# Two heads of a pair: attention products grouped by head instead of alternating, and one group of modulation products moved

**Trace summary.** How to read it: one execution, slowest core, us unless ns; L and a number is a source line. 1 busy time by engine, 2 the same in 40 slices (tenths; PEclk the granted TensorE clock), 3 DMA queues, 4 the chain that set the end, 5 groups by cost and what they waited for, 6 DMA issues and landing times.

```text
span 2132.0 us, 39494 instructions
## 1 busy us (share of the span) xinstructions
PE 1941.9 (91%) x17154; PEld 1657.9 (78%) x17154; DVE 845.0 (40%) x1454; ACT 722.0 (34%) x1237; POOL 35.4 (2%) x52
## 2 busy tenths in 40 slices
PE   6999977667677999999999999999899999999998
PEld 4788644334443788999977799997699998989998
DVE  1133311011010554545435554543754545555454
ACT  3011200000000454435333444433553444554353
POOL 0100000000000000000000000000000000000000
PEclk8999999989988999999999999999999999999999
DMA  9456999999999865645552574465284467333543
GB/s 403 183 233 262 374 427 428 428 428 428 428 428 427 335 244 231 268 171 238 192 208 105 221 276 177 189 236 237 100 326 168 173 255 303 119 119 128 189 149 129
DMA packets 40431, 552.28 MB, mean 259 GB/s; under 512 B 4480, under 2 KB 4864, under 8 KB 4992
## 3 DMA queue, kind: packets, MB, share of 16 engines
q1 hardware_dynamic: 33696, 454.17, 53.5%
q0 software_dynamic: 6624, 96.47, 11.0%
HBM read 549.58 MB, written 1.05 MB: 258 GB/s over the span
## 4 chain that ended last, share of the span: by engine, by line
PE 73%; DMA 19%; DVE 4%; ACT 2%; issue 1%; SPq 0%; DVEq 0%
PE bank L523 47%; DMA ada_ring<-in_moe_side 18%; PE bank L510 5%; PE bank L583 4%; PE bank L799 2%; PE bank L517 2%; PE bank L492 2%; PE bank L559 1%; PE bank L595 1%; PE bank L1039 1%; PE bank L939 1%; DMA ring<-in_ada_head 1%; PE bank L952 1%; ACT work L1433 1%; PE bank L568 1%
## 5 line engine op out<-in xcount | busy, mean ns | idle before, releaser
L523 PE MATMUL bank<-xsq_parts,ring_parts 128*128 128x256 f32 x1664 | 474.0, 285 | 0.0
L523 PEld LDWEIGHTS bank<-xsq_parts,ring_parts 128*128 128x128 f32 x1664 | 322.3, 194 | 0.0
L1183 ACT CAST mixT_parts<-ring 128x1024 fp32r<-128x1024 f32 (+1 forms) x152 | 151.8, 1003 | 190.9 <-PE bank L523 190.9
L523 PE MATMUL bank<-xsq_parts,mixT_parts 128*128 128x256 f32 x704 | 201.9, 287 | 2.8 <-DVE hT_parts L1630 2.8
L523 PE MATMUL bank<-hT_parts,mixT_parts 128*128 128x256 f32 x704 | 200.5, 285 | 0.0
L523 PE MATMUL bank<-xsq_parts,xn_parts 128*128 128x256 f32 x704 | 199.4, 283 | 0.0
L523 PE MATMUL bank<-hT_parts,xn_parts 128*128 128x256 f32 x704 | 199.4, 283 | 0.0
L1836 DVE TENSOR_TENSOR mixT<-mixT,bank 128x128 f32<-128x128 f32 x32 | 9.2, 288 | 342.1 <-ACT mixT L1316 342.1
L523 PEld LDWEIGHTS bank<-xsq_parts,mixT_parts 128*128 128x128 f32 x704 | 136.2, 194 | 4.7 <-issue 4.4
L2129 DVE TENSOR_TENSOR ring_parts<-ring,mixT_parts 128x1024 fp32r<-128x1024 f32 x88 | 107.2, 1225 | 77.2 <-ACT mixT_parts L1183 75.4
L523 PEld LDWEIGHTS bank<-hT_parts,mixT_parts 128*128 128x128 f32 x704 | 136.5, 194 | 0.0
(11 more groups left out here) (348 smaller groups left out, 4049.2 us busy)
## 6 DMA issues: line engine op xcount, KB each, us to landing
ring<-in_moe SPq DMA_DIRECT2D x48, 2048.0 KB, 27.2
ada_ring<-in_moe_side SPq DMA_DIRECT2D x48, 2048.0 KB, 26.0
ada_ring<-in_ada POOLq DMA_DIRECT2D x45, 2048.0 KB, 12.1
ring<-in_gu SPq DMA_DIRECT2D x44, 2048.0 KB, 7.9
ring<-in_down SPq DMA_DIRECT2D x32, 1408.0 KB, 6.1
ring<-in_na SPq DMA_DIRECT2D x12, 2048.0 KB, 9.6
ring<-in_out SPq DMA_DIRECT2D x10, 2048.0 KB, 7.9
ring<-in_qk SPq DMA_DIRECT2D x8, 2048.0 KB, 8.2
```

Of the source, the lines that this page charges most:

```text
L523: m = mm(dst, w[a], x[b], start=start and (a, b) == (0, 0), stop=stop and a == 1)
L1183: return nc.scalar.copy(o, i)
```

**Starting point.**

| what | value |
|---|---|
| time, median of 3 (lowest, highest) | 2127.81 us (2125.29, 2133.96) |
| profiled execution: time, span | 2133.96 us, 2132.0 us |
| TensorE matmul busy | 1941.9 us (91%) |
| VectorE, ScalarE busy | 845.0 us (40%), 722.0 us (34%) |
| chain that ended last, by engine | PE 73%, DMA 19%, DVE 4%, ACT 2% |
| granted clock, mean | 0.966 |

**Reference program.**

```python
# block 1, neighbourhood attention, 8 heads: 256 latent keys (masked, with bias) and 256 context keys
s = concatenate([q @ k.T + bias, q @ kc.T])          # per head
o = softmax(s) @ concatenate([v, vc])
# layers 1 and 4: stick-breaking attention, 16 heads
z = (q @ k.T) * scale
log_keep = where(past, log_sigmoid(-z), 0)
later = reverse_cumsum(log_keep) - log_keep
a = where(past, exp(log_sigmoid(z) + later), 0);  o = a @ v
# layer 2 (block attention; 256 tokens are one block: causal) and layer 3 (window of 128, with sinks), 16 heads
o = softmax(causal_or_window(rope(norm(q)) @ rope(norm(k)).T * scale)) @ v
# every layer: six modulation vectors from the conditioning
shift1, scale1, gate1, shift2, scale2, gate2 = split(silu(c) @ ada_w + ada_b, 6)
```

**Patch.** In each attention (`values` and the score products of the neighbourhood attention, `sb_output`, `sb_scores`, `sf_pair`, `swa_scores`, `swa_values`) the loop over the two heads goes from inside to outside: all products of one head are issued, then all of the other. The number and the shapes of the products stay. The 256-column and the 128-column score product of a head change places in layers 2 and 3. In the first layer the row products of modulation group 2, the two chunks 4 and 5, go from ahead of pair 4's projections to ahead of pair 7's; ScalarE's copy moves with them, and VectorE's addition (`take_mods(2, "step")`) moves behind the mask and softplus steps of the last pass.

```diff
--- before.py
+++ after.py
@@ -560,13 +560,12 @@
                            start=k == MIX_ORDER[0] and at == 0, stop=k == MIX_ORDER[-1], skip_group_check=True)
                 return m
 
-            def values(o, tiles, cols, probT=probT):
+            def values(o, h, tiles, cols, probT=probT):
 
                 for i, kt in enumerate(tiles):
                     (a, b), (c, d) = cols(kt)
-                    for h in range(2):
-                        m = mm(o[64 * h:64 * h + 64, a:b], vv[:, kt, 64 * h:64 * h + 64], probT[:, h, c:d],
-                               start=i == 0, stop=i == len(tiles) - 1, skip_group_check=True)
+                    m = mm(o[64 * h:64 * h + 64, a:b], vv[:, kt, 64 * h:64 * h + 64], probT[:, h, c:d],
+                           start=i == 0, stop=i == len(tiles) - 1, skip_group_check=True)
                 return m
 
             def tri(kt):
@@ -707,17 +706,20 @@
                     pe.wait_ge(na["pt_dve"], j)
                     pe.wait_ge(na["v_ready"], j)
 
-                    values(bank[3], range(4), lambda kt: ((0, T), (kt * T, (kt + 1) * T))).then_inc(na["o_done"], 1)
+                    for h in range(2):
+                        m = values(bank[3], h, range(4), lambda kt: ((0, T), (kt * T, (kt + 1) * T)))
+                    m.then_inc(na["o_done"], 1)
                 if not last:
                     pe.wait_ge(na["ada_row"], j + 1)
                     ada_columns(bank[2][:, 0:4], ada_rows[:, 0, :], 1)
                     ada_columns(bank[2][:, 4:8], ada_rows[:, 1, :], 1).then_inc(na["ada_done"], 1)
                     kc = qn[:, 0:T]
-                    for q in range(TT):
-                        for a, keys in enumerate((qk[:, T:2 * T], kc)):
-                            for h in range(2):
-                                hp = slice(64 * h, 64 * h + 64)
-                                m = mm(bank[4 + 2 * h + q][:, a * T:(a + 1) * T], qk[hp, q * P:(q + 1) * P], keys[hp, :], start=True, stop=True)
+                    for h in range(2):
+                        hp = slice(64 * h, 64 * h + 64)
+                        for q in range(TT):
+                            b = bank[4 + 2 * h + q]
+                            mm(b[:, 0:T], qk[hp, q * P:(q + 1) * P], qk[hp, T:2 * T], start=True, stop=True)
+                            m = mm(b[:, T:2 * T], qk[hp, q * P:(q + 1) * P], kc[hp, :], start=True, stop=True)
                     m.then_inc(na["scores"], 1)
 
             na_pair(0, True, False)
@@ -924,9 +926,9 @@
                             pe.wait_ge(sk["v_ready"], 4 * (sb_before(i) + 1))
                         else:
                             pe.wait_ge(o_low, PAIRS * i + j)
-                        for kt in range(TT):
-                            (a, b), (c, d) = tri(kt)
-                            for h in range(2):
+                        for h in range(2):
+                            for kt in range(TT):
+                                (a, b), (c, d) = tri(kt)
                                 m = mm(bank[3][64 * h:64 * h + 64, a:b], vv_all[:, kt, P * j + 64 * h:P * j + 64 * h + 64], probT_l[:, h, c:d],
                                        start=kt == 0, stop=kt == TT - 1, skip_group_check=True)
                         m.then_inc(sk["o_done"], 1)
@@ -946,10 +948,10 @@
                         if j == 0:
                             pe.wait_ge(sk["v_ready"], 4 * (sb_before(i) + 1))
                         pe.wait_ge(sk["qk_ready"], base + j + 1)
-                        for (a, b), keys, tokens in (((0, T), slice(T, T + P), slice(0, T)), ((T, TRI), slice(T + P, 2 * T), slice(P, T))):
-                            for h in range(2):
-                                hp = slice(64 * h, 64 * h + 64)
-                                m = mm(bank[4 + h][:, a:b], qk[hp, keys], qk[hp, tokens], start=True, stop=True)
+                        for h in range(2):
+                            hp = slice(64 * h, 64 * h + 64)
+                            mm(bank[4 + h][:, 0:T], qk[hp, T:T + P], qk[hp, 0:T], start=True, stop=True)
+                            m = mm(bank[4 + h][:, T:TRI], qk[hp, T + P:2 * T], qk[hp, P:T], start=True, stop=True)
                         m.then_inc(sk["scores"], 1)
 
                     def sb():
@@ -957,7 +959,7 @@
                         for c in range(2):
                             sb_values(c)
                         for j in range(PAIRS):
-                            if i == 0 and j == PAIRS // 2:
+                            if i == 0 and j == PAIRS - 1:
                                 group_rows(2, "step")
                             sb_queries(j)
                             if j >= 2:
@@ -987,10 +989,10 @@
                         if not first:
 
                             pe.wait_ge(sf["qr_ready"], j)
-                            for (a, b), tokens, keys in (((P, TRI), slice(P, T), slice(T, 2 * T)), ((0, P), slice(0, P), slice(T, T + P))):
-                                for h in range(2):
-                                    hp = slice(64 * h, 64 * h + 64)
-                                    m = mm(bank[4 + h][:, a:b], qr[hp, tokens], qr[hp, keys], start=True, stop=True)
+                            for h in range(2):
+                                hp = slice(64 * h, 64 * h + 64)
+                                mm(bank[4 + h][:, 0:P], qr[hp, 0:P], qr[hp, T:T + P], start=True, stop=True)
+                                m = mm(bank[4 + h][:, P:TRI], qr[hp, P:T], qr[hp, T:2 * T], start=True, stop=True)
                             m.then_inc(sf["scores"], 1)
                         if last:
                             group_rows(group_of(i, 3), "pairs")
@@ -1017,7 +1019,9 @@
                             pe.wait_ge(sf["pt_act"], j)
                             pe.wait_ge(sf["pt_dve"], j)
 
-                            values(bank[3], range(TT), tri, probT_l).then_inc(sf["o_done"], 1)
+                            for h in range(2):
+                                m = values(bank[3], h, range(TT), tri, probT_l)
+                            m.then_inc(sf["o_done"], 1)
 
                     def swa_keys():
                         n = FIRST["kv"]
@@ -1050,10 +1054,10 @@
 
                     def swa_scores(j):
                         pe.wait_ge(sf["qr_ready"], base + j + 1)
-                        for (a, b), tokens, n in (((P, TRI), slice(P, T), T), ((0, P), slice(0, P), P)):
-                            for h in range(2):
-                                hp = slice(64 * h, 64 * h + 64)
-                                m = mm(bank[4 + h][:, a:b], qr[hp, tokens], kr[hp, group(j), 0:n], start=True, stop=True)
+                        for h in range(2):
+                            hp = slice(64 * h, 64 * h + 64)
+                            mm(bank[4 + h][:, 0:P], qr[hp, 0:P], kr[hp, group(j), 0:P], start=True, stop=True)
+                            m = mm(bank[4 + h][:, P:TRI], qr[hp, P:T], kr[hp, group(j), :], start=True, stop=True)
                         m.then_inc(sf["scores"], 1)
 
                     def swa_turn(j):
@@ -1927,8 +1931,6 @@
                         if p == V_PIECES - 1:
                             sb_taken(0)
                     for j in range(PAIRS + 1):
-                        if i == 0 and j == PAIRS:
-                            take_mods(2, "step")
                         if j >= 1:
                             dve.wait_ge(sk["scores"], base + j)
                             if j >= 2:
@@ -1946,6 +1948,8 @@
                                 low_piece(i, V_PIECES + 2 * (j + 1) + f)
                         if j == 0:
                             take_mods(group_of(i, 2), "attn")
+                        if i == 0 and j == PAIRS:
+                            take_mods(2, "step")
                         if j == PAIRS:
                             low_out(0, 0)
                             low_out(0, 1)
```

**Predicted.** The prediction took TensorE to bound the touched stages, with almost no gaps. Neighbourhood attention 11, later layers 21 and the wait for the addition 5 summed to 37 us more, giving 2165 us, range 2147 to 2180.

**After the run.** Slower: a run takes 0.63% more time than it did.

| what | before | after |
|---|---|---|
| time, median of 4 runs (lowest, highest) | 2127.16 us (2125.29, 2133.96) | 2142.01 us (2139.21, 2144.13) |
| ratio, 95% interval | 1 | 1.0063 (1.0038 to 1.0089) |
| profiled execution: time, span | 2133.96 us, 2132.0 us | 2142.44 us, 2140.5 us |
| TensorE matmul busy | 1941.9 us | 1944.3 us |
| mean granted clock | 0.966 | 0.971 |

The kernel is slower by 0.63%, about 13 us; 37 us were forecast. The two profiled spans differ by 8.5 us only, because stages whose code is the same in both took less time in the profile after, at a higher mean granted clock: the feed-forward part of the first layer took 198.36 us (clock 0.98) before and 197.16 (0.99) after. So the profiles are compared stage by stage. (A stage runs from the first product of one part to the first of the next.)

What follows compares the result with a forecast made beforehand.

Steps and rivals of the forecast that it cites:

- That TensorE has next to no slack in these stages: In all three kinds of stage touched, TensorE runs almost without a gap, so gains or losses there land in the time.
- That alternating heads run side by side: Neighbourhood attention: alternating value and score records cost 0.117 and 0.121 us against 0.22 per projection record, two heads side by side.
- That records of one head, back to back, overlap with the other head in a single record: Attention calls: one head's records go one after another, one overlap at the head change; 3.3 us a neighbourhood call, 1.4 more.
- The term for the neighbourhood attention, 11 us: Neighbourhood attention: four pairs with two calls each, every call 1.4 us longer, make 11 us.
- The term for the four later layers, 21 us: Four later layers: 64 calls, each 1.21 us instead of 0.85, 0.36 more; 21 of 23 us counted for sliding-window slack.
- The wait for VectorE's addition, about 4.8 us: First layer: TensorE idles about 4.8 us before the next modulation rows, until VectorE's addition after its last softplus step.
- The microsecond or two for weights released later: Modulation row products: next group's weights, released later, may add a microsecond or two; the moved products still cost 3.6 us.
- The rival that was named: TensorE overlaps one head's consecutive records equally, through the smaller tile; only the wait remains, 2133 us, no change (same: 0.06).

**Why the prediction was right about the direction and wrong about the size.**

The kernel became 0.63% slower (1.0038 to 1.0089), about 13 us, for two reasons: the neighbourhood attention, where changing it alone cost 0.32% (0.18 to 0.46), and VectorE's late addition of the modulation, which alone cost 0.28% (0.12 to 0.43). The prediction said 37 us, and most of the excess was put on the attention products of the four later layers, which lost nothing.

- **That TensorE has next to no slack in these stages** was right where the runs test it. In the neighbourhood attention the two product calls of a pair grew by 0.91 and 0.96 us, together 1.87, and the distance from one pair's projection to the next grew by 29.71 - 27.83 = 1.88 us; one wait of 1.0 us for projection weights fell to 0.2 and took up most of one call's loss. The expert stage behind it kept its length to 0.8 us (490.34 and 491.12) and only began later. In the first layer the longer wait and the slower products, 3.82 + 1.68 = 5.5 us, come back in a stage 5.65 us longer. In layers 2 to 4 nothing was lost, so nothing tests it there.
- **That alternating heads run side by side** was right: 16 records of half an array in 1.88 us, 0.117 each, against 0.22 for full ones. The Trainium skill, TensorEngine Tiling (Array Packing), section Key Properties, states that different tiles of the array can run products in parallel; the trace agrees with these numbers.
- **That records of one head, back to back, overlap with the other head in a single record** was the step that failed. In the kernel after, where a call of the neighbourhood attention has eight records of one head and then eight of the other, four records of the first head pass alone, about 0.22 us apart, then the second head starts beside the remaining four. The line numbers show it: four records of the latent-key product pass in 0.54 us, two of each head, and only then the first head's last context-key product. So four records of each head go side by side at the change of heads, where the prediction had one. A run of eight records therefore costs 2.8 to 2.9 us a call, in place of 1.9, and not 3.3.
- **The term for the neighbourhood attention, 11 us,** was therefore too large: 6.5 us in the stage, 7 us by the time of the kernel with that part alone (0.32%, 4 to 10 us).
- **The term for the four later layers, 21 us,** was wrong altogether. Their runs have four records a head, and the second head starts at once (the records of the two heads alternate in the trace although the program has them one head after the other): a score call takes 0.86 us in place of 0.85, the block-attention layer 137.41 in place of 137.45 us, the sliding-window layer 93.26 in place of 94.74, and the kernel with these layers alone changed measured 1.0007 (0.9991 to 1.0023). That the shorter run and not the narrower product spares them was shown by the neighbourhood attention in runs of two products (four records), all 256 columns wide: 28.0 us a pair, against 27.8 for alternation and 29.7 for runs of four products (eight records).
- **The wait for VectorE's addition, about 4.8 us,** came as forecast in place and cause. It was 4.08 us long (0.26 before), shorter than forecast: VectorE's masking no longer stands behind the addition, which before waited 0.82 us for TensorE's column products, so from the end of these products to the end of the softplus step 4.0 us pass in place of 4.8. But it cost more than its length, which the prediction did not have: the row products behind it took 7.07 us in place of 5.39, with the granted clock at 0.52 in their first half. That the two together, 5.5 us more, come near the 4.8 is luck: one miss made up for the other. With the addition alone moved, the wait was 4.09 us, the products took 7.20 us and the stage grew by 5.65 us; with the rows and their copy alone moved, the wait for the addition was 0.3 us and the granted clock stayed at 1.00. The Trainium skill, TensorE: Matmul & The Clock Gate, section HAM oscillation — how this bites in real kernels, states that a wait between bursts of products can return the clock to half; the trace agrees: the three kernels with the 4.1 us gap have the slow products behind it (6.67 to 7.20 us), and the kernel before, without the gap, has them in 5.39.
- **The microsecond or two for weights released later** was right in size where the rows moved alone: 1.4 us of waiting for a transfer, within the interval of the time (1.0003, 0.9990 to 1.0015). In the whole change no such wait appears: the DMA share is 1.02 in the gap and 0.18 right behind it, so the wait for the addition most likely covers the transfer.
- **The rival that was named,** that consecutive records of one head overlap as well because their tile is small, is out: in a run of eight records those that pass alone stand about 0.22 us apart, as full ones do. Its outcome, no loss in the later layers, came all the same, by the early start of the second head.

What stays open: why the second head can start just when the first has four records left, and whether the number is the same for other shapes. Only runs of two, four and eight records were seen here.

**What to carry to other kernels.**

Products on different halves of the array need not alternate one by one: in this kernel runs of four records of one half cost next to nothing (0.86 us a call in place of 0.85, and 28.0 us a pair in place of 27.8), and in runs of eight only four of the eight records overlapped, so look at the starts of the records in a long and in a short call before a loss is multiplied by all calls. Before an operation of another engine is moved later, look for the PSUM bank that TensorE may not write until it is done; here the gap of 4 us that opened there was paid with slow products behind it as well. Where stages of the same code differ by a microsecond or more from profile to profile, as the feed-forward part did here, a cause of a few microseconds is read in its own stage and confirmed by a kernel with that part alone.

**What the runs showed of the hardware that was not expected.**

- TensorE starts records of the second half of the array ahead of records of the first half that stand before them in the program: it did so with four records of the first half left, in score products (64 contracted partitions) by their line numbers, and in value products (64 output partitions) by the starts: four records alone, then two together at 159.77 us in the kernel after.
- A gap of 4.1 us with almost no products was followed by a stretch with the granted clock at half (0.50 to 0.52 in the first 2.7 to 3.5 us): 7.07, 6.67 and 7.20 us for 96 records in the three kernels with the gap, 5.39 us in the kernel before.
